# New sample states made in the B and O chunks from a second load of the state

## The edit

The samples' states are read in the chunks ga 2 to gb 1, each buffer being given to the next state as soon as it has been read; nothing is written into them. All eight states are then loaded a second time, into the two ST buffers and two new ones (STV, over a place that GS has left), and the sixteen steps ride in the B and O chunks, two in each, at slots 6 and 12. ScalarE's `alone` copies go with them, two at the head of each B and O chunk. The samples' norm moves from slot 1 of gb 3 to slot 1 of gb 2. B's product goes through TB instead of T2. The first lines of the diff are the table of rides (slot, what, number).

```diff
@@ -93,12 +93,15 @@
 COL = {"u": 0, "v": 1024, "q": 2048, "f": 3072, "i": 4096, "g": 5120, "ga": 6144, "gb": 7168}
 RIDES = {("ga", 0): [(0, "o", 0), (9, "norm", 0)],
          ("ga", 1): [(0, "o", 1), (4, "within", 0), (9, "norm", 1)],
-         ("ga", 2): [(0, "o", 2), (4, "read", 0), (9, "norm", 2), (10, "step", 0), (12, "step", 1)],
-         ("ga", 3): [(0, "o", 3), (4, "read", 1), (9, "norm", 3), (10, "step", 2), (12, "step", 3)],
-         ("gb", 0): [(0, "read", 2), (4, "step", 4), (6, "step", 5), (8, "read", 3), (12, "step", 6), (14, "step", 7)],
-         ("gb", 1): [(0, "read", 4), (4, "step", 8), (6, "step", 9), (8, "read", 5), (12, "step", 10), (14, "step", 11)],
-         ("gb", 2): [(0, "read", 6), (4, "read", 7), (10, "step", 12), (12, "step", 13)],
-         ("gb", 3): [(1, "norm", 4), (6, "step", 14), (10, "step", 15)]}
+         ("ga", 2): [(0, "o", 2), (4, "read", 0), (9, "norm", 2), (12, "read", 1)],
+         ("ga", 3): [(0, "o", 3), (4, "read", 2), (9, "norm", 3)],
+         ("gb", 0): [(0, "read", 3), (4, "read", 4), (8, "read", 5), (12, "read", 6)],
+         ("gb", 1): [(0, "read", 7)],
+         ("gb", 2): [(1, "norm", 4)],
+         ("gb", 3): []}
+for _k in range(4):
+    RIDES["B", _k] = [(6, "step", 2 * _k), (12, "step", 2 * _k + 1)]
+    RIDES["O", _k] = [(6, "step", 8 + 2 * _k), (12, "step", 9 + 2 * _k)]
 BY_M = [(m, k) for ks in (range(4), range(4, 8)) for m in range(2) for k in ks]
 BY_K = [(m, k) for k in range(8) for m in range(2)]
 ENDS_LAST = [(m, k) for ks in (range(4), range(4, 6), range(6, 8)) for m in range(2) for k in ks]
@@ -263,6 +266,8 @@
         QQ = at("qq", [P, HEADS, T], F32, O_Q)
         KK = at("kk", [P, HEADS, T], F32, O_K)
         ST = at("st", [P, 2, HEADS, P], F32, O_K)
+        STV = at("stv", [P, 2, HEADS, P], F32, O_V)
+        TB = at("tb", [P, 2, T], F32, O_F)
         STB = at("stb", [P, 2, HEADS, P], F32, O_H2)
         IT = at("it", [P, TT, D], F32, O_I)
         VT = at("vt", [P, TT, D], F32, O_V)
@@ -390,6 +395,10 @@
 
             return (STB[:, s % 2] if s % 4 < 2 else ST[:, 1 - s % 2], s % 4)
 
+        def late_state(s):
+
+            return (ST if s % 4 < 2 else STV)[:, s % 2], s % 4
+
         def square_slot(n):
 
             return T1[:, n % 4 // 2, n % 2, :]
@@ -912,7 +921,8 @@
                                         ALU.add).then_inc(aux_out, 1)
                         mark["read", l, n] = x[0]
                     elif what == "step":
-                        s, (old, _) = n // 2, state(n // 2)
+                        s, (old, place) = n // 2, late_state(n // 2)
+                        dve.wait_ge(sem(f"ss_in{place}"), 16 * (2 * l + s // 4 + 1))
                         b = aux()
                         for h in range(4 * (n % 2), 4 * (n % 2) + 4):
                             ins = V.scalar_tensor_tensor(old[:, h, :], old[:, h, :], BS[:, h, s:s + 1],
@@ -949,14 +959,16 @@
 
                 for k in range(4):
                     c, j = BASE[l, "B"] + k, k % 2
+                    for _, what, n in RIDES["B", k]:
+                        ride(what, n)
                     if k < 3:
                         after(c)
                     dve.wait_ge(psum_out, c)
                     dve.wait_ge(unit_used, ENDS[c])
-                    V.tensor_tensor(T2[:, :, :], PS[:, 2 * j:2 * j + 2, 0:T], GB[:, 2 * k:2 * k + 2, :],
+                    V.tensor_tensor(TB[:, :, :], PS[:, 2 * j:2 * j + 2, 0:T], GB[:, 2 * k:2 * k + 2, :],
                                     ALU.mult).then_inc(psum_out, 1)
                     dve.wait_ge(psum_out, c + 1)
-                    see.step(V.tensor_tensor(SA[:, 2 * k:2 * k + 2, :], SA[:, 2 * k:2 * k + 2, :], T2[:, :, :],
+                    see.step(V.tensor_tensor(SA[:, 2 * k:2 * k + 2, :], SA[:, 2 * k:2 * k + 2, :], TB[:, :, :],
                                              ALU.add), sem("merged"))
                     see.next(sem("merged_hi"))
                     V.tensor_tensor(v3(H2L)[:, 2 * k:2 * k + 2, :], SA[:, 2 * k:2 * k + 2, :],
@@ -966,6 +978,8 @@
                         after(c)
                 gate_dve(l, 16, ADA_TILES * l + 16)
                 for k in range(4):
+                    for _, what, n in RIDES["O", k]:
+                        ride(what, n)
                     if k < 3:
                         after(BASE[l, "O"] + k)
                     gated_chunk(BASE[l, "O"] + k, k)
@@ -1388,9 +1402,6 @@
                 act.wait_ge(sem("it_zero"), l + 1)
                 for k in range(4):
                     c, j = BASE[l, "ga"] + k, k % 2
-                    if k >= 2:
-                        alone(2 * k - 4)
-                        alone(2 * k - 3)
                     act.wait_ge(aux_out, mark["o", l, k])
                     o_square(OT[:, :])
                     root(512)
@@ -1401,12 +1412,10 @@
 
                 for k in range(4):
                     c, j = BASE[l, "gb"] + k, k % 2
-                    for n in ((4, 5, 6, 7), (8, 9, 10, 11), (12, 13), (14, 15))[k]:
-                        alone(n)
-                    if k == 2:
+                    if k == 1:
                         act.wait_ge(aux_out, mark["read", l, NS - 1])
                         o_square(OS[:, :, :].rearrange("p h t -> p (h t)"))
-                    if k == 3:
+                    if k == 2:
                         root(512)
                     act.wait_ge(unit_used, ENDS[c])
                     if k == 3:
@@ -1416,10 +1425,10 @@
                     A.activation(GB[:, 2 * k:2 * k + 2, :], banks(j), ACT.Sigmoid).then_inc(psum_out, 1)
                     hi_next(c)
 
-                for n in range(2):
-                    act.wait_ge(sem(f"st_stored{n}"), 16 * 2 * (l + 1))
                 for k in range(4):
                     c, j = BASE[l, "B"] + k, k % 2
+                    alone(2 * k)
+                    alone(2 * k + 1)
                     if k < 3:
                         hi_next(c)
                     act.wait_ge(sem("merged"), 4 * l + k + 1)
@@ -1428,6 +1437,8 @@
                     if k == 3:
                         hi_next(c)
                 for k in range(4):
+                    alone(8 + 2 * k)
+                    alone(9 + 2 * k)
                     out_chunk(BASE[l, "O"] + k, k)
                 square_x(2 * l + 1)
                 pre_norm_act(l, ADA_TILES * l + 24, H1H if l == 0 else None)
@@ -1589,22 +1600,35 @@
                     elif s == 3:
                         pool.wait_ge(aux_out, mark["o", l, 3])
                     else:
+                        pool.wait_ge(aux_out, mark["read", l, s - 4])
+                    pool.dma_start(t, a["state_hgrn"][l, s].rearrange("h k v -> k h v"))\
+                        .then_inc(sem(f"st_in{place}"), 16)
+
+                def load_late(s):
+
+                    t, place = late_state(s)
+                    if s < 2:
+                        pool.wait_ge(aux_out, mark["read", l, NS - 1])
+                    elif s < 4:
+                        pool.wait_ge(sem("on_made"), 5 * l + 5)
+                    else:
                         pool.wait_ge(sem(f"st_stored{place}"), 16 * (2 * l + 1))
                     pool.dma_start(t, a["state_hgrn"][l, s].rearrange("h k v -> k h v"))\
-                        .then_inc(sem(f"st_in{place}"), 16)
-
+                        .then_inc(sem(f"ss_in{place}"), 16)
 
                 pool.wait_ge(aux_out, mark["s2", l])
                 pool.dma_start(out["sp"][l, 0].rearrange("h k v -> k h v"), ST[:, 1]).then_inc(sem("sp_stored"), 16)
-                for s in range(3):
+                for s in range(NS):
                     load_state(s)
+                for s in range(4):
+                    load_late(s)
                 for s in range(NS):
-                    if s + 3 < NS:
-                        load_state(s + 3)
-                    t, place = state(s)
+                    t, place = late_state(s)
                     pool.wait_ge(aux_out, mark["st", l, 2 * s + 1])
                     pool.dma_start(out["ss"][l, s].rearrange("h k v -> k h v"), t)\
                         .then_inc(sem(f"st_stored{place}"), 16)
+                    if s + 4 < NS:
+                        load_late(s + 4)
 
             pool.wait_ge(unit_used, len(UNITS))
             pool.dma_start(WR[:, :, :], a["w_router"][0].rearrange("(k p) e -> p k e", p=P)).then_inc(sem("wr_in"), 16)
@@ -1983,16 +2007,17 @@
                 for k in range(4):
                     c = BASE[l, "B"] + k
                     if k == 0:
-                        channels(H1, l, lambda d: pe.wait_ge(sem("o_lo"), 4 * l + d // 2 + 1), BY_K)(c, 0, k)
+                        channels(H1, l, lambda d: pe.wait_ge(sem("o_lo"), 4 * l + d // 2 + 1), BY_K,
+                                 riding("B", k))(c, 0, k)
                     else:
-                        channels(H1, l)(c, k % 2, k)
+                        channels(H1, l, side=riding("B", k))(c, k % 2, k)
                 for k in range(4):
```

(6 more changed lines are left out.)

## What the kernel has to compute

```python
def step(S, xs):
    ...
    o = jnp.einsum('bhts,bhsv->bhtv', scores, ib) + jnp.einsum('bhtk,bhkv->bhtv', qb * jnp.exp(bcum), S)
    ...
    S_new = jnp.exp(btot)[..., None] * S + jnp.einsum('bhsk,bhsv->bhkv', kdec, ib)
    return S_new, o
...
o = _rmsnorm(o, hg_norm_w).astype(h.dtype)
o = (o * jax.nn.silu(g).reshape(B, T, HG_HEADS, HG_DV)).reshape(B, T, HG_WIDTH)
merged = jax.nn.sigmoid(ga) * (a @ w_branch_a) + jax.nn.sigmoid(gb) * (o @ w_branch_b)
return merged @ w_out, s_new, v
```

## Where the time went without the edit

| | |
|---|---|
| median of 3 executions | 2396.23 us (2389.98 to 2397.5) |
| the profiled execution | 2402.61 us, span 2400.8 us |
| PE, PEld, DVE, ACT busy | 94%, 85%, 69%, 52% |
| chain that ended last | PE 78%, DVE 9%, DMA 6%, issue 4%, ACT 3% |
| states, each load or store | 512 KB, 5.1 to 6.3 us to landing |

### One profiled run, no edit

The page is one execution under the profiler, slowest core; times in us unless marked ns, Lnnn a source line. Parts: engine busy times, 40 slices in busy tenths (PEclk is TensorE's granted clock), DMA queues, the critical chain, the costliest instruction groups (busy, mean ns, idle before and its releaser), DMA issues.

```text
span 2400.8 us, 36171 instructions
## 1 busy us (share of the span) xinstructions
PE 2261.6 (94%) x13675; PEld 2040.8 (85%) x13675; DVE 1646.9 (69%) x1767; ACT 1253.6 (52%) x1267; POOL 79.9 (3%) x117
## 2 busy tenths in 40 slices
PE   7999999997999979999989799999999999999996
PEld 4999898987999969999989687787888888888885
DVE  5666567576555464655666568888878888887886
ACT  4533235454445444223434356576757667676764
POOL 3000000101000010000010100000000000000000
PEclk9999999998999989999999879999999999999998
DMA  8534344654656634233444238898989889898984
GB/s 270 179 122 144 106 150 150 206 172 131 191 183 193 198 110 148 81 101 97 141 147 143 107 140 316 285 353 296 344 303 359 328 320 352 299 344 317 353 322 165
DMA packets 279078, 520.14 MB, mean 217 GB/s; under 512 B 17911, under 2 KB 191049, under 8 KB 278962
## 3 DMA queue, kind: packets, MB, share of 16 engines
q1 hardware_dynamic: 270656, 493.94, 59.4%
q0 software_dynamic: 7936, 23.24, 3.1%
q10 hardware_dynamic: 370, 1.35, 0.2%
HBM read 507.19 MB, written 11.27 MB: 216 GB/s over the span
## 4 chain that ended last, share of the span: by engine, by line
PE 78%; DVE 9%; DMA 6%; issue 4%; ACT 3%; SPq 0%; DVEq 0%; ACTq 0%; POOL 0%; POOLq 0%
PE ps L1688 10%; PE ps L1689 9%; PE ps L1722 8%; DMA mraw<-in_w_exp_up 5%; PE ps L2102 5%; PE ps L2103 5%; PE ps L2108 5%; PE ps L1741 4%; PE ps L2139 4%; PE ps L2145 4%; PE ps L2140 4%; PE ps L1844 3%; PE ps L2071 2%; PE ps L1648 2%; PE ps L1747 2%
## 5 line engine op out<-in xcount | busy, mean ns | idle before, releaser
L1009 DVE TENSOR_TENSOR mlo<-mraw,mhi 128x2048 fp32r<-128x2048 f32 (+1 forms) x319 | 691.7, 2168 | 89.2 <-ACT mhi L1468 77.5
L1468 ACT ACTIVATE mhi<-mraw 128x2048 fp32r<-128x2048 f32 (+1 forms) x320 | 582.8, 1822 | 291.4 <-DMA mraw<-in_w_exp_up 214.5
L488 DVE TENSOR_TENSOR wlo<-raw,whi 128x1024 fp32r<-128x1024 f32 x332 | 405.3, 1221 | 289.9 <-ACT whi L1209 267.9
L1688 PE MATMUL ps<-h1h,whi 128*128 128x320 f32 x1248 | 400.9, 333 | 18.6 <-DVE h1l L578 12.0
L1209 ACT ACTIVATE whi<-raw 128x1024 fp32r<-128x1024 f32 x332 | 330.7, 1046 | 116.8 <-PE ps L1747 75.2
L1689 PE MATMUL ps<-h1l,whi 128*128 128x320 f32 x1248 | 379.2, 315 | 0.0
L2102 PE MATMUL ps<-mhi,xeh 128*128 128x512 f32 (+1 forms) x864 | 328.2, 380 | 5.4 <-DVE sg L1129 3.6
L2103 PE MATMUL ps<-mhi,xel 128*128 128x512 f32 (+1 forms) x864 | 323.1, 374 | 0.0
L1688 PEld LDWEIGHTS ps<-h1h,whi 128*128 128x128 f32 x1248 | 241.8, 194 | 24.2 <-issue 22.7
L1689 PEld LDWEIGHTS ps<-h1l,whi 128*128 128x128 f32 x1248 | 242.1, 194 | 2.7 <-issue 2.7
L2108 PE MATMUL ps<-mlo,xeh 128*128 128x512 f32 (+1 forms) x864 | 226.1, 373 | 0.0
(11 more groups left out here) (344 smaller groups left out, 3201.5 us busy)
## 6 DMA issues: line engine op xcount, KB each, us to landing
mraw<-in_w_exp_down SPq DMA_DIRECT2D x198, 512.0 KB, 6.4
mraw<-in_w_exp_gate SPq DMA_DIRECT2D x154, 512.0 KB, 4.7
mraw<-in_w_exp_up SPq DMA_DIRECT2D x144, 512.0 KB, 5.8
raw<-in_w_in SPq DMA_DIRECT2D x128, 512.0 KB, 3.8
raw<-in_w_ada SPq DMA_DIRECT2D x96, 512.0 KB, 3.7
mraw<-in_w_exp_gate SPq DMA_DIRECT2D x72, 384.0 KB, 3.5
mraw<-in_w_exp_up SPq DMA_DIRECT2D x72, 384.0 KB, 4.5
raw<-in_w_ffn_gate SPq DMA_DIRECT2D x22, 512.0 KB, 5.4
```

The source lines that it names most:

```text
L488: V.tensor_tensor(WLO[:, (u - 1) % RAW_UNITS, 0:w], RAW[:, u % RAW_UNITS, 0:w], WHI[:, u % HI_UNITS, 0:w].bitcast(F32), ALU.subtract).then ...
L1009: V.tensor_tensor(MLO[:, (n - 1) % RAW_RING, 0:w], MRAW[:, n % RAW_RING, 0:w], MHI[:, n % HI_RING, 0:w].bitcast(F32), ALU.subtract).then_i ...
L1468: A.activation(MHI[:, n % HI_RING, 0:w], MRAW[:, n % RAW_RING, 0:w], ACT.Copy).then_inc(m_hi, 1)
L1688: M.matmul(out_, w, v[0], start=start, stop=False, skip_group_check=True)
```

## A guess before measuring

The prediction took TensorE to set the pace where the change acts. New waits of 45 us plus 6 us of clock less 14 us back made 37 us slower: 2433 us, 2411 to 2453 in 8 of 10 cases.

## Measured

Change in run time: +2.1%.

The changed kernel takes 2450.38 us, the median of four executions (2438.16 to 2456.8), where the kernel before takes 2396.86 us beside it. The ratio is 1.0214, with a 95% interval of 1.0187 to 1.0241. It is slower by 53.5 us. The profiled execution took 2456.8 us, with a span of 2455.0 us.

The account below looks back on a forecast made before the run.

Parts of the forecast that it names:

- The new wait: In B and O, TensorE stands at slot 6 until ScalarE makes im: 21 us in layer 0, 24 in layer 1.
- The clock that the pauses cost: Pauses of TensorE over the B and O chunks also cost granted clock, perhaps 6 us in all.
- What comes back: From ga 2 to the hand-over to B, less idle and lost clock: 6 to 8 us per layer, about 14 in all.
- The sum: Whole kernel: 45 + 6 - 14 = 37 us slower; slower by over 0.3% had a chance of 0.86.
- The moved work cancels: The steps' matmuls are moved into B and O, not removed, so their own time cancels.
- the second loads are free: The second loads of the states, 512 KB each, have buffers and time enough; no cost was given.
- The other side: ScalarE reaches im in time, freed gb and hand-over give 14 us: about 2382 us; faster by over 0.3%: 0.09.

## Review

### Why the prediction was right, and which of its terms was mis-sized

**Main cause.** ScalarE's `im` copies, the operands of the steps, are made too late in B and O. Each engine works through its program in order, and the change put the two copies of a chunk behind the `h2h` copy (B) or the weight copies (O) of the chunk before, which wait for that chunk's end; TensorE wants the first copy six slots into the next chunk. It stood 15 times, 39.6 us in all, and after most of these pauses it worked at its lower clock. With nothing altered but these copies moved a chunk earlier, the kernel took 2372.5 us instead of 2450.4 (2445.2 when it was measured again), which is less than the 2396.9 of before. In the traces B and O took 160.0 us instead of 223.9: 39.8 us less of idle and 23.9 us less of lost clock. (Lost clock is the length of a stretch times the share of the full clock that was not granted.) The Trainium skill, TensorE: Matmul & The Clock Gate, section Architectural detail, calls the queues of ScalarE and VectorE strict FIFO; the trace agrees: in B 1 of layer 0 ScalarE idled 5.15 us for `h2h` and made the `im` copies only after it.

**The new wait (predicted 45 us).** The prediction had TensorE stand in the B and O chunks until ScalarE, held by its other copies, has made `im`. This was right in place and nearly in size: 39.6 us, where the kernel before had 3.6 us. Layer 0 had 22.7 us where 21 were predicted, layer 1 had 16.9 where 24 were. The mean pause was 2.6 us, the longest 5.0 us.

**The clock that the pauses cost (predicted 6 us).** This is the mis-sized term, and the main reason why 37 us were forecast and 53.5 came. In B and O the lost clock went from 3.3 to 23.9 us, 20.6 us more. After one pause of 5.0 us in layer 0 each product took 0.27 us instead of 0.15 for 5 us. After two shorter ones, of 2.4 and 1.6 us, the products were fast at once, but all four stages lost clock: the granted clock of B and O was 0.89 and 0.88 in layer 0, 0.88 and 0.93 in layer 1. The prediction had seen the clock at 0.89 in one stretch of 15 us with a pause, with 1.65 us lost, but priced the pauses of sixteen chunks at 6 us, not even four times that. Fifteen times 1.65 us would be 24.8 us, near the 23.9 that came. With the copies early only in O, the clock was 1.00 in O and 0.87 and 0.88 in B, and the kernel took 2417.6 us, between the two. The Trainium skill, the same page, section What's actually happening, says that the array's clock follows how busy TensorE has been recently, and that the slower level is the default. B and O agree with the first of these, with 0.87 to 0.93 where TensorE paused and 1.00 where it did not. One chunk does not fit it by the busy time that the profile records: gb 0 of layer 1, with a clock of 0.57 while TensorE was busy for 24.04 of 24.3 us.

**What comes back (predicted 14 us).** The prediction expected less idle and less lost clock at the end of gb and at the hand-over to B. In the change itself the idle came back as predicted: ga to O of both layers had 23.0 us of it before, and after the change 9.1 us besides the new wait, 13.9 us less. The lost clock did not come back; in ga and gb it rose by 12.0 us in the first trace. Once the copies are early, both come back, and the kernel is 24.3 us faster than before. By the traces, idle falls there from 17.5 to 7.3 us in ga and gb and from 5.5 to 1.75 us in B and O, and lost clock by 6.5 and 3.3 us: 23.7 us in all. The norm made a chunk earlier is likely a part of it: with reads and norm back in their old slots and early copies the kernel took 2386.1 us, 13.6 us more, and TensorE's wait for the normed output at the hand-over was 9.0 us instead of 1.8.

**The sum.** Predicted were 45 + 6 - 14 = 37 us. By the first trace of the change it is 39.6 + 32.6 - 13.9 = 58.3 us, where 32.6 is the lost clock of B and O (20.6) and of ga and gb (12.0); the span grew by 54.2 us. The difference holds 1.7 us less outside these stages, and lost clock that this reckoning also counts over idle time. The measured time lies 2.6 us below the upper end of the stated range, and it is there in part by luck, as the wait came 5.4 us shorter than predicted while the clock cost over five times its term.

**The moved work cancels, the second loads are free.** Both were right. With the copies early, B and O grew by 22.8 us; adding the 3.7 us of idle and 3.3 us of clock that they lost gives some 30 us of step work, and ga and gb fell by 48.1 us, of which 46.7 are these 30 and the 10.2 of idle and 6.5 of clock named above. The transfers ran at up to 224 GB/s in B with no wait for a second load.

**The other side.** The prediction's strongest way to a faster kernel was that ScalarE gets to `im` in time, which would give about 2382 us. Its condition did not hold in the change; where a run made it hold, the time was 2372.5 us.

**Not foreseen.** In gb 0 of layer 1, where the change packs four reads, the clock was 0.57 in its first trace and 0.75 in the second. In ga and gb of both layers the lost clock was 20.5 us in the first trace, against 8.5 before; in the second it was about as before, and the kernel was still slower by 48 us. So the low clock of this chunk adds to the time of some executions, but is not what decided: with the reads spread, the norm late and the copies late the kernel took 2456.3 us, no better than the change.

### What to carry to other kernels

When work moves from one stage to another, ask of every operand it needs which instruction stands ahead of its maker in the same engine's program, and what that one waits for; here the copies of 0.7 us had their inputs long ready, and as they stood behind a wait for the previous chunk's end, the kernel took 70 to 78 us more than with the copies early, 61 to 64 us of it in the two stages where they are used. Make such operands a chunk ahead, where the buffers allow it. Price a pause of TensorE with the slower products behind it, taken from the rows after a pause of similar length, and multiply by the number of such pauses.

### What the runs showed of the hardware that was not expected

TensorE's clock fell in one chunk without a pause that would explain it. In gb 0 of layer 1, where four reads (products of 8 columns between the large ones) ride in one chunk, TensorE was busy for 24.04 of 24.3 us, and yet the granted clock was 0.57, and 0.63 in the next chunk; single products went from 0.15 to 0.27 us near 1250 us of the span with no wait in the 15 us ahead but one of 0.3 us. Four traces of kernels whose program is the same in ga and gb up to there gave 0.57 and 0.75 (the change, twice), 0.62 (copies early in O only) and 1.00 (all copies early), and 24.3, 20.2, 22.5 and 14.8 us for the chunk. With two reads in the chunk it was 1.00 in two traces, one with late and one with early copies; before the change, with two reads and four halves of steps, it was 0.83 beside a wait of 2.5 us. What decides between these executions stays open. The kernels differ in B and O of layer 0, far ahead of the chunk, and that this has a part in it is not excluded. The short wait for a state's first load does not sort them: it was 0.3 us where the clock was 0.57, 1.1 us at 0.75, none at 0.62, and 0.4 us where the clock stayed at 1.00. Whether the narrow products alone invite the fall was not tried.
